# From the sixth expert on, each expert's hidden transposes and down product follow its own gate and up products

### What is the reference?

```python
def hier_moe(h, w_group, b_group, w_er, b_er, w_gate, w_up, w_down):
    ...
    g_sel = jnp.argmax(g_logit, axis=-1)                   # one of 4 groups
    ...
    top_v, top_i = lax.top_k(e_logit, MOE_TOP_K)           # two of its 8 experts
    gate = jax.nn.softmax(top_v, axis=-1) * p_g[:, None]
    ...
    def expert_block(args):
        xb, e = args
        return (jax.nn.silu(xb @ w_gate[e]) * (xb @ w_up[e])) @ w_down[e]
    ...
    y = jnp.zeros_like(t).at[tok_sorted].add(ybuf[dest] * gate_sorted[:, None])
```

### What was edited?

From expert 5 on, TensorE runs gate and up of e, the row transposes of e+1, the hidden transposes of e and the down product of e, and VectorE follows that order. Experts 0 to 4 keep the order of before, with the down product of 4 before expert 5 begins. SyncE loads the down matrix of e+3 behind gate and up of e+3, and GpSimd issues the scatter of e ahead of the gather of e+4.

```diff
--- before.py
+++ after.py
@@ -755,39 +755,49 @@
         def pe_moe(pe, l):
             b0 = NE * l
 
-            def step(e, par, c, turn=0, first=False, last=False):
-
-
-                b, o = par, 1 - par
+            def gate_up(e, par, c, turn):
+
                 pe.wait_ge(e_xe, b0 + e + 1)
 
                 if l or not (isinstance(e, int) and e < 2):
                     pe.wait_ge(e_h, b0 + e - 1)
-                if last:
-                    pe.wait_ge(e_h, b0 + e)
-                    pe_ht(o, e_ht)
-                pe_gu(pe, b, lambda k: w_wait(k, c, turn), e_gu, c % 3,
-                      halves=isinstance(e, int) and e in HALVED)
-                if not (first or last):
-                    pe.wait_ge(e_h, b0 + e)
-                    pe.sem_inc(passed, 1)
-                    pe_ht(o, e_ht)
+                pe_gu(pe, par, lambda k: w_wait(k, c, turn), e_gu, c % 3, halves=isinstance(e, int) and e in HALVED)
+
+            def next_rows(e, par):
+                pe.wait_ge(xg_ld[1 - par], x_count(e, par))
+                pe.sem_inc(passed, 1)
+                pe_x(1 - par, e_xt)
+
+            def hidden(e, par):
+                pe.wait_ge(e_h, b0 + e + 1)
+                pe.sem_inc(passed, 1)
+                pe_ht(par, e_ht)
+
+            def down(e, par, c, turn=0):
+                pe.wait_ge(e_he, b0 + e + 1)
+                w_wait(2, c, turn)
+                if l or not (isinstance(e, int) and e < 2):
+                    pe.wait_ge(e_y, b0 + e - 1)
+                pe_dn(par, e_dn, c % 3)
+
+            def ahead(e):
+
+                gate_up(e, e % 2, e, 0)
+                if e:
+                    hidden(e - 1, 1 - e % 2)
+                next_rows(e, e % 2)
+                if e == 4:
+                    late_transposes()
+                if e:
+                    down(e - 1, 1 - e % 2, e - 1)
+
+            def whole(e, par, c, turn=0, last=False):
+
+                gate_up(e, par, c, turn)
                 if not last:
-                    pe.wait_ge(xg_ld[o], x_count(e, par))
-                    pe.sem_inc(passed, 1)
-                    pe_x(o, e_xt)
-                if isinstance(e, int) and e == 4:
-                    late_transposes()
-                if not first:
-                    down(e, par, c - 1, turn)
-
-            def down(e, par, c, turn=0):
-                o = 1 - par
-                pe.wait_ge(e_he, b0 + e)
-                w_wait(2, c, turn)
-                if l or not (isinstance(e, int) and e < 3):
-                    pe.wait_ge(e_y, b0 + e - 2)
-                pe_dn(o, e_dn, c % 3)
+                    next_rows(e, par)
+                hidden(e, par)
+                down(e, par, c, turn)
 
             def w_wait(k, c, turn):
 
@@ -825,22 +835,20 @@
             pe.wait_ge(xg_ld[0], 16 * (NE // 2) * l + 16)
             pe_x(0, e_xt)
             pe_keep_busy(6, 512)
-            step(0, 0, 0, first=True)
+            ahead(0)
             pe_overflow_lists(pe, l)
             for e in range(1, 5):
-                step(e, e % 2, e)
+                ahead(e)
+            hidden(4, 0)
             pe.wait_ge(g_O.s, 2 * (l + 1))
-            pe.sem_inc(passed, 1)
-            step(5, 1, 5)
-            step(6, 0, 6)
+            down(4, 0, 4)
+            whole(5, 1, 5)
+            whole(6, 0, 6)
             with pe.Fori(0, (NE - 8) // 6) as i:
                 for c in range(7, 13):
-                    step(i * 6 + c, c % 2, c, i * 2)
+                    whole(i * 6 + c, c % 2, c, i * 2)
             n = overflow_count(pe, l)
-            step(NE - 1, 1, NE - 1, last=True)
-            pe.wait_ge(e_h, b0 + NE)
-            pe_ht(1, e_ht)
-            down(NE, 0, NE - 1)
+            whole(NE - 1, 1, NE - 1, last=True)
 
             def body(j):
                 o = ov[l]
@@ -929,19 +937,19 @@
             y0 = 8 * (NE - NL) * l
 
             def he(e, par):
-                dve.wait_ge(e_ht, b0 + e)
-                if l or not (isinstance(e, int) and e < 3):
-                    dve.wait_ge(e_dn, b0 + e - 2)
-                dve_he(1 - par, e_he)
+                dve.wait_ge(e_ht, b0 + e + 1)
+                if l or not (isinstance(e, int) and e < 2):
+                    dve.wait_ge(e_dn, b0 + e - 1)
+                dve_he(par, e_he)
 
             def y(e, par):
-                dve.wait_ge(e_dn, b0 + e)
-                if not (isinstance(e, int) and e < 3):
-                    dve.wait_ge(y_st[1 - par], y0 + (e - 3 - (1 - par)) * 8 + 16)
+                dve.wait_ge(e_dn, b0 + e + 1)
+                if not (isinstance(e, int) and e < 2):
+                    dve.wait_ge(y_st[par], y0 + (e - 2 - par) * 8 + 16)
                 elif l:
-                    dve.wait_ge(y_st[1 - par], y0)
+                    dve.wait_ge(y_st[par], y0)
                     dve.wait_ge(mg_mm.s, NT * l)
-                dve_y(1 - par, e_y)
+                dve_y(par, e_y)
 
             def rest(e, par):
                 he(e, par)
@@ -954,23 +962,24 @@
                 V(tv.scalar_tensor_tensor(xv[:, t, :], YK[a], rt("gates_y")[:, a:a + 1], xv[:, t, :], ALU.mult, ALU.add))
 
             hid(0, 0)
-            for e in (1, 2):
+            for e in (1, 2, 3):
                 hid(e, e % 2)
-                rest(e, e % 2)
-            hid(3, 1)
-            rest(3, 1)
+                rest(e - 1, 1 - e % 2)
             hid(4, 0)
-            he(4, 0)
+            he(3, 1)
             dve.wait_ge(g_Om.s, 2 * l + 2)
             V(tv.tensor_copy(OHT, bank[0]), g_O)
-            y(4, 0)
-            with dve.Fori(0, (NE - 6) // 2) as i:
+            y(3, 1)
+            rest(4, 0)
+            hid(5, 1)
+            rest(5, 1)
+            with dve.Fori(0, (NE - 8) // 2) as i:
                 for k in range(2):
-                    hid(i * 2 + 5 + k, 1 - k)
-                    rest(i * 2 + 5 + k, 1 - k)
-            he(NE - 1, 1)
-            hid(NE - 1, 1)
-            he(NE, 0)
+                    hid(i * 2 + 6 + k, k)
+                    rest(i * 2 + 6 + k, k)
+            for e in range(NE - NL, NE):
+                hid(e, e % 2)
+                he(e, e % 2)
 
             def body(j):
                 o = ov[l]
@@ -1048,12 +1057,11 @@
             for e in range(1, 5):
                 gate_up(e, e % 3)
                 rows(e - 1, (e - 1) % 3)
+            rows(4, 1)
             with sp.Fori(0, (NE - 8) // 6) as i:
                 for c in range(5, 11):
                     gate_up(i * 6 + c, c % 3)
-                    rows(i * 6 + (c - 1), (c - 1) % 3)
-            rows(NE - 4, (NE - 4) % 3)
-            sp.wait_ge(e_dn, b0 + NE - 2)
+                    rows(i * 6 + c, c % 3)
             for b in range(2):
                 sp.wait_ge(y_st[b], 8 * (NE - NL) * (l + 1))
 
@@ -1135,8 +1143,8 @@
             pool.wait_ge(g_sc.s, l + 1)
             with pool.Fori(0, (NE - 4) // 2) as i:
                 for k in range(2):
+                    store(i * 2 + k, k)
                     fetch(i * 2 + 4 + k, k)
-                    store(i * 2 + k, k)
             for e in range(NE - 4, NE - NL):
                 store(e, e % 2)
```

### What does the profiler show before the change?

How to read it: one execution, slowest core, us unless ns; L and a number is a source line. 1 busy time by engine, 2 the same in 40 slices (tenths; PEclk the granted TensorE clock), 3 DMA queues, 4 the chain that set the end, 5 groups by cost and what they waited for, 6 DMA issues and landing times. The chain is left out here.

```text
span 1550.6 us, 19068 instructions
## 1 busy us (share of the span) xinstructions
PE 1383.1 (89%) x7123; PEld 667.2 (43%) x7123; DVE 530.7 (34%) x1252; ACT 245.9 (16%) x522; POOL 195.1 (13%) x362
## 2 busy tenths in 40 slices
PE   6999998999998888888889989999999888888886
PEld 3454584454333333333336548865333333333332
DVE  6999986252111111111123156635111110111015
ACT  3211121020110000000012145421000000000002
POOL 5300000011111111111100000001211111111100
PEclk9999999999999999999999999999999999999999
DMA  8313535369999999999997110188999999999996
GB/s 251 126 55 86 72 123 215 139 240 409 425 426 425 428 426 427 426 427 426 428 371 265 55 55 1 59 322 326 419 425 426 424 428 426 427 426 427 426 427 250
DMA packets 75309, 479.36 MB, mean 309 GB/s; under 512 B 16408, under 2 KB 23320, under 8 KB 49648
## 3 DMA queue, kind: packets, MB, share of 16 engines
q1 hardware_dynamic: 62672, 454.36, 72.3%
q0 software_dynamic: 11152, 19.27, 3.5%
q10 hardware_dynamic: 1424, 4.89, 0.8%
HBM read 468.01 MB, written 26.74 MB: 319 GB/s over the span
## 5 line engine op out<-in xcount | busy, mean ns | idle before, releaser
L718 PE MATMUL psum<-ring,work 128*64 128x512 f32 x704 | 334.1, 631 | 48.6 <-DMA ring<-in_moe_w_up 48.6
L719 PE MATMUL psum<-ring,work 128*64 128x512 f32 x704 | 334.5, 632 | 0.0
L912 DVE TENSOR_TENSOR work<-work,psum 64x512 f32<-64x512 f32 x64 | 44.1, 690 | 541.4 <-ACT work L870 541.3
L718 PEld LDWEIGHTS psum<-ring,work 128*64 128x64 f32 x704 | 98.9, 144 | 261.1 <-issue 220.5
L733 PE MATMUL psum<-ring,work 128*64 128x512 f32 x704 | 160.7, 598 | 31.1 <-DVE work L915 30.8
L718 PE MATMUL psum<-work 128*64 128x512 f32 x320 | 151.1, 628 | 25.3 <-DMA work<-in_moe_w_up 25.3
L870 ACT ACTIVATE work<-psum 64x512 f32<-64x512 f32 x64 | 37.8, 590 | 791.4 <-PE psum L719 791.4
L719 PE MATMUL psum<-work 128*64 128x512 f32 x320 | 151.4, 630 | 0.0
L918 DVE COPY work<-psum 128x512 f32<-128x512 f32 x60 | 41.5, 692 | 231.0 <-PE psum L733 231.0
L1823 PE MATMUL psum<-ring,hT 128*128 128x512 f32 x256 | 113.7, 601 | 0.0
L719 PEld LDWEIGHTS psum<-ring,work 128*64 128x64 f32 x704 | 99.1, 145 | 1.9
(11 more groups left out here) (387 smaller groups left out, 1607.7 us busy)
## 6 DMA issues: line engine op xcount, KB each, us to landing
ring<-in_moe_w_down SPq DMA_DIRECT2D x44, 2048.0 KB, 36.6
ring<-in_moe_w_gate SPq DMA_DIRECT2D x40, 2048.0 KB, 32.0
ring<-in_moe_w_up SPq DMA_DIRECT2D x40, 2048.0 KB, 36.5
work<-in_moe_w_gate SPq DMA_DIRECT2D x20, 2048.0 KB, 32.0
work<-in_moe_w_up SPq DMA_DIRECT2D x20, 2048.0 KB, 36.5
hT<-in_moe_w_down SPq DMA_DIRECT2D x20, 2048.0 KB, 36.8
ring<-in_hyb_w_in SPq DMA_DIRECT2D x5, 2048.0 KB, 8.8
ring<-in_moe_w_gate SPq DMA_DIRECT2D x8, 1024.0 KB, 8.0
```

The costliest lines, as they stand in the source:

```text
L718: nc.tensor.matmul(bank[2 + b][0:BLK, :], x, g[:, c, :], start=c == 0, stop=c == KC - 1)
L719: i = nc.tensor.matmul(bank[2 + b][BLK:P, :], x, u[:, c, :], start=c == 0, stop=c == KC - 1)
L912: nc.vector.tensor_tensor(HD[b], AA[b], bank[2 + b][BLK:P, :], ALU.mult).then_inc(done, 1)
```

### How fast was the old version?

| what | value |
|---|---|
| time, median of 3 runs | 1556.68 us (1551.08 to 1557.32) |
| profiled execution: time, span | 1552.39 us, 1550.6 us |
| TensorE matmuls busy | 1383.1 us (89%) |
| VectorE, ScalarE, GpSimd busy | 530.7, 245.9, 195.1 us |
| HBM read, written | 468.01 MB, 26.74 MB |
| SiLU (L870), product (L912), mean of one | 590 ns, 690 ns |
| copy of a result of the last two experts (ScalarE, L899), two halves | 1.17 us |
| issue to landing of a 2 MB expert load, median | 32.0 to 36.8 us |

### What was expected?

The stream of expert weights (DMA, 427 GB/s) was taken to set the pace; nothing from the loop plus 2 to 5.4 us gained at the layer ends gave 1552.5 us, range 1545 to 1559.

### What happened to the run time?

About level: a run takes 0.32% more time than it did.

The changed kernel takes 1558.32 us, median of 12 runs (1555.99 to 1563.47); the kernel before takes 1552.72 us, median of 12 runs. The ratio is 1.0032, 95% interval 1.002 to 1.0043: some 5 us slower. The profiled execution of the changed kernel took 1559.24 us, with a span of 1557.4 us against 1550.6 us before.

The account below looks back on a forecast made before the run.

Parts of the forecast that it names:

- a gain at the end of both layers: End of each layer: final adds start near 1530.5 instead of 1533.2 us, 2.7 or 1 us gained, 2 to 5.4 in all.
- The loop: Expert steps in the middle of each layer: bytes and slots stay the same, so no change in time expected.
- exposed chain: TensorE's step: SiLU and product lose their cover, about 0.9 us more per expert, fitting into the idle 2.75 us.
- The early reload: End of each layer: reload of scattered rows, before issued only at 1521.54 us, now queues directly behind the last weights.
- when the last gate and up product starts: End of layer: last up matrix lands about 4.9 us later, yet last down product ends near 1527.6 us (1528.05 before).
- the lower clock: Last gate and up partly at the lower clock: gain 1 instead of 2.7 us per layer; low-clock starts put at 1.7 us.

### Why was the prediction wrong?

The prediction was 1552.5 us, about 4 us faster than the time it started from, as the sum of nothing in the loop and a gain at the end of both layers. The measured change is some 5 us slower (1558.32 us, ratio 1.0032, 1.002 to 1.0043). The time it started from, 1556.68 us, was the median of three runs; that of twelve is 1552.72 us. So it is luck that the measured time still lies in the stated range, 1545 to 1559 us: with the later start the same range would have ended near 1555 us.

**The loop: right.** The prediction said that each expert's exposed chain (SiLU, product, hidden transposes and their copy, for which TensorE now waits) costs about 0.9 us and that the wait for the next up matrix swallows it. Where TensorE sets the pace, in the first four steps of the new order, a step took 13.2 to 13.5 us against 12.5 to 12.7 us before, so 0.7 to 0.9 us more; from the 13th expert on DMA set the pace in both kernels, at 427 GB/s, with 15.38 us a step after and 15.36 us before. A kernel that kept the new order for experts 5 to 29 and gave only experts 30 and 31 the old one took 1551.31 us, ratio 1.0002 (0.9989 to 1.0014) to the kernel before. So neither the chain nor, with it, the scatter ahead of the gather costs any time that can be measured.

**The early reload: right.** The prediction said that the reload of the scattered rows is issued earlier and that VectorE stops waiting for it. In layer 1 it was issued at 1514.68 instead of 1521.54 us, and the waits of 2.07 and 1.61 us are gone. With the reload held back in the changed kernel, the time rose by 4.5 us to 1562.87 us, and VectorE waited 5.92 us for it.

**The step that failed: when the last gate and up product starts.** The prediction said that the last up matrix lands 4.9 us later, behind the down matrix of expert 30, and still let the last down product end near 1527.6 us, half a microsecond earlier than before. It does not write down where it put the start between the two. From that start to the end the changed kernel needs 13.5 us without the lower clock (15.2 less 1.7), so 1527.6 us puts the start near 1514 us: 1.4 us later than the 1512.74 us of before, not 4.9. With 4.9 us it is 1517.6 us, and the same sum puts the first final add near 1534 us, behind the 1533.2 us of before instead of 2.7 us ahead of it. Counted from the first gate product of the layer, the last gate and up started 5.5 us later in layer 0 and 5.9 us later in layer 1 than before. How the prediction came to its value is not on record. Reckoned one matrix back from 1519 us, where the DMA share falls to half, the start would be 1514 us; but that fall is no measure of a landing, as the last load landed only at 1522.7 us.

**What came on top.** From that start to the end of the last down product the changed kernel needs as long as before, 15.2 against 15.3 us in layer 0. It no longer has the down product of expert 30 in there, but it waits 1.57 us for SiLU and product with nothing to do, and the down product took 5.35 us instead of 3.65 us, at a granted clock of 0.71 from 805 to 810 us and of 0.50, the lower level of 1.2 GHz, from 808 to 810 us. The prediction had named the lower clock, with 1.7 us for each layer, but as a part of gate and up. So the last down product ends 5.4 us later in layer 0, of which the early reload gives back 2.8 us to the first final add (VectorE's sum of the merges and the reloaded rows); 2.6 us remain there, and 3.1 us at the last add. In layer 1 it is 5.5 us, 1.9 us given back, 3.7 us left at the first add and 4.2 us at the last. There the lower clock also has a hand in the start: the down product of expert 30, just ahead of it, took 5.35 us, and the last up matrix had landed 0.2 us before it was used.

**The main cause, stated outright.** The change puts the down matrix of expert 30 ahead of gate and up of expert 31 in a stream that is saturated, so the longest piece of work left in each layer, gate and up of the last expert with all that follows, starts one 2 MB matrix later. One matrix is 4.9 us at 427 GB/s. With the load order alone put into the kernel before, and its order of products kept, the last gate and up started 4.4 and 5.6 us later than before, and the kernel took 1562.42 us against 1552.09 us, ratio 1.0068 (1.0053 to 1.0082). With the order of before for the last two experts alone, in loads and products, the changed kernel's loss was gone (ratio 1.0002). The last load of all landed within 0.7 us of before: the stream did not grow, its order changed. The Trainium skill, page "DMA: Bandwidth & Descriptors", section "Queues, rings and completion order", says: "On each SDMA engine descriptors are consumed in ring order", though a later one may finish its write before an earlier one. The trace agrees: at the end of layer 1 the last four matrices landed in the order of their issue, 4.9 to 5.2 us apart, and the up matrix with one more matrix ahead of it was used 4.4 to 5.9 us later.

**What stays open.** The changed kernel with the order of before for its last two experts should have been faster than the kernel before by the early reload, and was not by more than its interval (at most 0.1%). In its profiled execution 1.75 us were gained in layer 0, the last gate and up of layer 1 ran 1.7 us longer at the lower clock, and 3.8 us were lost between the layers, in a product of the mixer and in the router, at a granted clock of 0.55 and 0.60 in two windows of 6 us. Between the layers the six profiled kernels took 243.4 to 247.2 us, two of the three with an early reload longer than the one before by 1.7 and 3.8 us, and one of the three without it by 2.1 us. Whether these clocks go with the early reload or vary from execution to execution was not settled. Nor was it settled why the load order alone has a larger ratio than the whole change. An early reload that is worth some 4.5 us would account for it, as the changed kernel with its reload held back took as long as the load order alone (1562.87 and 1562.42 us); but in the profiled execution of the load order alone the final adds began within 1 us of the changed kernel's, so this is not shown.

### What carries over to other kernels?

In a saturated stream of loads an order that is neutral for every step in the middle still decides which load is last but one: put ahead whatever has the longest work behind it, and reckon the end of the stream by itself. Take the start of that work from the row of the instruction that uses the load, not from the slice in which the mean DMA share falls: before, the share fell to half some 3.7 us ahead of the last landing. A wait that falls away is worth only the distance to the next engine in line: the reload's wait was removed, and the final adds then waited for the merges.

### What did the runs show of the hardware?

The lower clock moved with the idle time. Before, the gate and up products that followed a wait of 2.2 to 3.1 us for DMA took 8.6 to 8.8 us instead of 7.1 us, but for the first of them in each layer. After, no such wait was longer than 1.9 us; gate and up took 7.1 us, and the down product behind two further waits of 0.5 to 1.0 us took 5.1 to 5.35 us instead of 3.65 us in about every second step. The waits ahead of a product do not decide it alone: behind the same waits of 1.57 and 0.52 us the last down product took 5.35 and 5.11 us in the two layers of the changed kernel, and 3.65 us in both with the reload held back. A dummy matmul of 128 x 512 on all 128 columns of weights took 0.95 us (2.84 us for three), where the gate and up products with 64 columns of weights each started every 0.43 us in pairs.

A scatter issued by GpSimd while the weights streamed took 8.0 us to land (median). In the kernel with the load order alone, whose last scatters were issued as the stream ran out, these took 4.9 and 4.0 us, against 9.0 and 7.7 us before. So they were issued 4.4 and 5.7 us later than before and landed only 0.3 and 2.0 us later, and the reload, which waited for them, was no later than that.
